# A hybrid decoder layer on 8 cores: FFN gate by the Silu table on ScalarE, attention moved beside the down pieces, RG-LRU steps spread over the gate and up pieces

## The diff under test

- The FFN gate: ScalarE applies Silu itself (`AF.Silu`); DVE's first multiply (SG) is gone, and what is left is one `tensor_tensor` (`ffn_prod`, lane "HD"). Bank G is now released by ScalarE (`f_a`).
- Attention of tile n starts at k = 22 in place of 17, so all nine steps stand beside down pieces 0, 2, ... 16. The transposes of its result go from down pieces 11 to 14, one each, to pieces 20 and 21, two each. `down_evac(T, 0)` is called in DVE's program after attention's step k = 27.
- The RG-LRU steps and the second LayerNorm have other places among the 22 pieces; the squares for the RMS norm lie in the convolution's tile, and their sum goes to k = 24 to 30.
- In the front DVE calls `side(4u+3)` ahead of `lru_second(u-1)`.
- The two copies of the key and value caches (992 KB each) are issued after the first loads of FFN weights, no longer before them.

```diff
-ATT_AT = 17
+ATT_AT = 22
-CONV = (0, 1, 8, 9)
-CAST = (1, 2, 9, 10)
-GATE = (2, 3, 10, 11)
-NEG = (3, 4, 11, 12)
-ROOT = (5, 13)
-SCAN = (6, 7, 14, 15)
-MIXL = (7, 8, 15, 16)
-SQ_ADD = (9, 16, 16)
-SUMS = 17
-LN2_STAT = (2, 2, 3, 4)
-LN2_ROOT = 5
-LN2_MUL = (5, 5, 11, 12)
-LN2_ADD = (10, 10, 13, 13)
-Y_STORE = (13, 14, 16, 17)
-X_LOAD = (16, 17, 19, 20)
+CONV = (1, 3, 10, 12)
+CAST = (2, 4, 11, 13)
+GATE = (3, 5, 12, 14)
+NEG = (4, 6, 13, 15)
+ROOT = (7, 16)
+SCAN = (8, 9, 17, 18)
+MIXL = (9, 10, 18, 19)
+SQ_ADD = (24, 25, 26)
+SUMS = ATT_AT + 8
+LN2_STAT = (2, 4, 5, 6)
+LN2_ROOT = 7
+LN2_MUL = (5, 7, 13, 14)
+LN2_ADD = (11, 11, 14, 16)
+Y_STORE = (15, 15, 18, 20)
+X_LOAD = (18, 19, 21, 21)
...
-                pe.wait_ge(*f_v[T, f - 2, "SG"])
+                pe.wait_ge(*f_a[T, f - 2])
...
                     if i % 2 == 0:
                         mix(n, NF + i // 2)
-                    if 11 <= i < 15:
-                        mix_transposes(n, i - 11)
+                    if i >= 20:
+                        mix_transposes(n, 2 * i - 40)
+                        mix_transposes(n, 2 * i - 39)
                 down(T, i)
...
-            ac.activation(sg[:, f % 2, :], ps[(2 * f) % 4][:, :], AF.Tanh, scale=0.5).then_inc(*f_a.tick(T, f))
+            ac.activation(sg[:, f % 2, :], ps[(2 * f) % 4][:, :], AF.Silu).then_inc(*f_a.tick(T, f))
...
                 side(4 * u + 2)
+                side(4 * u + 3)
                 if u:
                     lru_second(u - 1)
...
-                side(4 * u + 3)
...
-            stt(g, g, 1.0, ps[(2 * f) % 4][:, :], ALU.add, ALU.mult).then_inc(*f_v.tick(T, f, "SG"))
-            stt(hidT[:, f, :], g, 0.5, ps[(2 * f + 1) % 4][:, :], ALU.mult, ALU.mult).then_inc(*f_v.tick(T, f, "HD"))
+            ve.tensor_tensor(hidT[:, f, :], sg[:, f % 2, :], ps[(2 * f + 1) % 4][:, :], ALU.mult).then_inc(*f_v.tick(T, f, "HD"))
...
                 for k in range(NF, ATT_END):
                     mix(n, k)
+                    if k == NF + 5:
+                        down_evac(T, 0)
                 norm_var(n)
                 norms(n)
```

More of the change, by code:

```diff
@@ L254, in sq_of @@
     def sq_of(T, c):
+        if T > M0:
+            return slot_of(T, c).xc
         return gates[c] if c < 2 and T != SMP else slot_of(T, c).y1
@@ L355, in ssq_ps @@
     def ssq_ps(T):
-        return ps[5][0:NS, 0:8] if T == SMP else ps[6][:, 0:8]
+        return ps[5][0:NS, 0:8] if T == SMP else ps[6 if T == M0 else 4][:, 0:8]
     def bank_q(T, s):
@@ L413, in sum_sq @@
                 pe.wait_ge(*l_v[T, 3, "QA"])
+                if T > M0:
+                    pe.wait_ge(*a_a[T, 14, "EXP"])
                 for s in range(nsub):
-                    m = pe.matmul(ssq_ps(T)[:, 2 * s:2 * s + 2], gates[0][:, s * nt:(s + 1) * nt], ones_f[:, 0:2], start=True, stop=True)
+                    m = pe.matmul(ssq_ps(T)[:, 2 * s:2 * s + 2], sq_of(T, 0)[:, s * nt:(s + 1) * nt], ones_f[:, 0:2], start=True, stop=True)
             m.then_inc(*l_p.tick(T, "SSQ"))
@@ L624, in att_pv @@
                     pe.wait_ge(*a_v[n, s - 1, j, "SCL"])
-                elif j == 1 and n > M0:
-                    pe.wait_ge(*l_v[n, "RV"])
             pe.wait_ge(*a_v[n, it, "MSK"])
@@ L649, in mix @@
                     lru_gates(n, c)
-            if k == SUMS:
-                sum_sq(n)
             if ATT_AT <= k < ATT_AT + 8:
@@ L657, in mix @@
                 att_pv(n, 2 * (k - ATT_AT) - 1)
+            if k == SUMS:
+                sum_sq(n)
         def gate_up(T, f):
@@ L674, in gate_up @@
             if f >= 2:
-                pe.wait_ge(*f_v[T, f - 2, "SG"])
+                pe.wait_ge(*f_a[T, f - 2])
                 if last:
-                    pe.wait_ge(*f_v[SMP, f - 2, "SG"])
+                    pe.wait_ge(*f_a[SMP, f - 2])
             for k in range(8):
@@ L825, in xr_evac @@
                 ac.wait_ge(*l_a[T - 1, c, "HS"])
+                if T - 1 > M0:
+                    ac.wait_ge(*l_p[T - 1, "SSQ"])
             elif T == 0:
@@ L1021, in h_copy, with ffn_silu @@
                     psb[bank_ht(T, s)][:, :].rearrange("p (a b) -> p a b", b=128)[:, :, 0:nt]).then_inc(*o_a.tick(T, s, "HTC"))
-        def ffn_tanh(T, f):
+        def ffn_silu(T, f):
             ac.wait_ge(*f_p[T, f, "G"])
@@ L1031, in ffn_tanh @@
                     ac.wait_ge(*f_v[SMP, f - 2, "HD"])
-                ac.activation(sg_e(f), ps[4 + (2 * f) % 4][:, 0:NS], AF.Tanh, scale=0.5).then_inc(*f_a.tick(SMP, f))
+                ac.activation(sg_e(f), ps[4 + (2 * f) % 4][:, 0:NS], AF.Silu).then_inc(*f_a.tick(SMP, f))
         def mix(n, k):
@@ L1104, in act_program @@
                     late_norm(T - 1, k)
-                ffn_tanh(T, k)
+                ffn_silu(T, k)
             if n < TEND:
@@ L1202, in sq_add @@
                 ve.wait_ge(*l_v[T, c - 1, "QA"])
-            ve.tensor_tensor(gates[0], gates[0], sq_of(T, c), ALU.add).then_inc(*l_v.tick(T, c, "QA"))
+            ve.tensor_tensor(sq_of(T, 0), sq_of(T, 0), sq_of(T, c), ALU.add).then_inc(*l_v.tick(T, c, "QA"))
         def rstd_in(T):
@@ L1475, in ln_add, with ffn_prod @@
                 *o_v.tick(T, s, which, "ADD"))
[L1477 to L1478 removed]
+        def ffn_prod(T, f):
             ve.wait_ge(*f_a[T, f])
[L1480 removed]
+            ve.wait_ge(*f_p[T, f, "U"])
+            ve.tensor_tensor(hidT[:, f, :], sg[:, f % 2, :], ps[(2 * f + 1) % 4][:, :], ALU.mult).then_inc(*f_v.tick(T, f, "HD"))
             if is_last(T):
[L1482 removed]
                 ve.wait_ge(*f_a[SMP, f])
[L1484 to L1489 removed]
                 ve.wait_ge(*f_p[SMP, f, "U"])
[L1491 to L1492 removed]
+                ve.tensor_tensor(hid_e[:, f, :], sg_e(f), ps[4 + (2 * f + 1) % 4][:, 0:NS], ALU.mult).then_inc(*f_v.tick(SMP, f, "HD"))
         def down_evac(T, dh):
@@ L1595, in dve_program @@
                     late_norm(T - 1, k)
-                ffn_silu(T, k)
+                ffn_prod(T, k)
             if n < TEND:
@@ L1599, in dve_program @@
                     mix(n, k)
+                    if k == NF + 5:
+                        down_evac(T, 0)
                 norm_var(n)
                 norms(n)
[L1602 to L1605, removed]
+            else:
+                smp_evac(0)
+                down_evac(T, 0)
+                smp_evac(1)
+            down_evac(T, 1)
             if n < TEND:
@@ L1789, in sp_program @@
             x_load(M0, s)
-        sp.dma_start(out=ks[:, 0:124, :], in_=ck[:, 4:128, :]).then_inc(*d_out.tick("ksc"))
-        sp.dma_start(out=vs[:, 0:124, :], in_=cv[:, 4:128, :]).then_inc(*d_out.tick("vsc"))
         sp.wait_ge(*l_p[M0, "SSQ"])
@@ L1797, in sp_program @@
             dn_load(M0, i)
+        sp.dma_start(out=ks[:, 0:124, :], in_=ck[:, 4:128, :]).then_inc(*d_out.tick("ksc"))
+        sp.dma_start(out=vs[:, 0:124, :], in_=cv[:, 4:128, :]).then_inc(*d_out.tick("vsc"))
         for T in range(M0, TEND):
```

## The computation

```python
z = einsum('bsd,de->bse', x, w_in) + b_in            # D_MODEL 1024 -> 512+512+512+128+128
xr, gate, q, k, v = split(z)
xc = causal_conv(xr, width 4)                        # depthwise
r, i = sigmoid(xc @ w_a + b_a), sigmoid(xc @ w_x + b_x)      # 8 blocks of 64
a = exp(-8 * r * softplus(-lambda)); u = sqrt(1 - a*a) * (i * xc)
h_t = a_t * h_{t-1} + u_t                            # the RG-LRU
y_lru = gelu(gate) * h
y_attn = softmax attention, window 128, 8 heads, 2 kv heads, learned sinks, rotary q and k
mixed = concat[rms_norm(y_lru), rms_norm(y_attn)]
h1 = layer_norm(ALPHA * x + mixed @ w_out + b_out)
hid = silu(h1 @ w_gate) * (h1 @ w_up)                # D_FF 2816
h2 = layer_norm(ALPHA * h1 + hid @ w_down)
```

## The kernel as it stood

| | us |
|---|---|
| three runs, median (lowest to highest) | 1887.5 (1882.03 to 2045.38) |
| the profiled execution, its own time | 1887.38 |
| its span on the slowest core (core 1) | 1885.8 |
| spans of the 8 cores | 1871.3 to 1885.8 |
| front, to the first FFN piece | 0 to about 415 |
| one of the six like stages (T = 9 to 14) | 187.5 |
| of it: FFN pieces, down pieces, out_proj, proj | 105.5, 41.1, 13.8, 26.7 |
| last stage and tail (T = 15) | from about 1694 |

### Its profile

One profiled execution on the slowest core, in us unless ns is written; L12 is line 12 of the kernel. 1 busy time (PEld: TensorE's weight loads), 2 busy tenths in 40 slices (PEclk: granted clock), 3 DMA queues, 4 the chain that ended last, 5 costly groups with the idle time before them and its releaser, 6 DMA issues.

```text
span 1885.8 us, 27600 instructions; the slowest of 8 cores (1871.3 to 1885.8 us)
## 1 busy us (share of the span) xinstructions
PE 1605.4 (85%) x8282; PEld 727.8 (39%) x8282; DVE 1298.2 (69%) x2394; ACT 784.5 (42%) x1408; POOL 118.8 (6%) x82
## 2 busy tenths in 40 slices
PE   5666876589899889988998899889988998896994
PEld 2322332244344334433443344334433443343531
DVE  2684788587748974897489748874896489745525
ACT  3786786636315421542154215431643164313100
POOL 2200002000200010002000100020001000100000
PEclk9787897799999989999999899999999999997997
DMA  9999972714451545154415451545154415432532
GB/s 167 147 135 120 121 101 76 98 53 139 152 139 34 162 155 136 34 168 151 133 40 170 146 130 41 167 150 128 46 172 145 123 46 170 146 104 63 180 91 82
DMA packets 92983, 224.50 MB, mean 119 GB/s; under 512 B 16708, under 2 KB 36292, under 8 KB 92104
## 3 DMA queue, kind: packets, MB, share of 16 engines
q1 hardware_dynamic: 63272, 180.82, 30.4%
q0 software_dynamic: 29568, 41.93, 17.9%
HBM read 246.88 MB, written 37.10 MB: 151 GB/s over the span
## 4 chain that ended last, share of the span: by engine, by line
PE 49%; DVE 24%; issue 17%; ACT 5%; DMA 4%; DVEq 1%; ACTq 0%; POOL 0%; POOLq 0%
PE ps L717 16%; PE ps L679 6%; PE ps L383 5%; PE ps L735 5%; PE ps L694 5%; DVE lt L1138 4%; DVE hs_sb L1138 3%; PE ps L392 3%; DVE bnst L1449 3%; DVE lt L1184 3%; DMA xh<-xpreT 2%; PE ps L424 2%; DVE xh L1138 2%; DVE lt L1196 1%; PE ps L616 1%
## 5 line engine op out<-in xcount | busy, mean ns | idle before, releaser
L679 PE MATMUL ps<-h1T,wgu 128*128 128x512 bf16 x1408 | 356.2, 395 | 48.2 <-DVE hs_sb L1138 46.8
L694 PE MATMUL ps<-h1T,wgu 128*128 128x512 bf16 x1408 | 342.5, 383 | 0.0
L717 PE MATMUL ps<-wdn,hidT 128*128 128x512 bf16 x1408 | 318.0, 379 | 2.0 <-DVE hidT L1138 2.0
L679 PEld LDWEIGHTS ps<-h1T,wgu 128*128 128x128 bf16 x1408 | 133.6, 100 | 230.5 <-issue 103.6
L694 PEld LDWEIGHTS ps<-h1T,wgu 128*128 128x128 bf16 x1408 | 139.9, 99 | 171.1 <-issue 13.4
L717 PEld LDWEIGHTS ps<-wdn,hidT 128*128 128x128 bf16 x1408 | 131.9, 98 | 161.5 <-issue 17.1
L1027 ACT ACTIVATE hs_sb<-ps 128x512 f32<-128x512 f32 x176 | 104.2, 592 | 194.3 <-PE ps L679 126.6
L1138 DVE SCALAR_TENSOR_TENSOR xh<-xh,st,vrow_sb 128x1024 f32<-128x1024 f32 (+1 forms) x132 | 168.8, 1283 | 7.5 <-DVE st L1471 0.5
L1138 DVE SCALAR_TENSOR_TENSOR hs_sb<-hs_sb,ps 128x512 f32<-128x512 f32 x176 | 120.2, 683 | 65.5 <-ACT hs_sb L1027 49.3
L1138 DVE SCALAR_TENSOR_TENSOR xh<-xh,ps 128x512 f32<-128x512 f32 (+1 forms) x66 | 41.0, 682 | 171.2 <-PE ps L717 122.7
L1138 DVE SCALAR_TENSOR_TENSOR hidT<-hs_sb,ps 128x512 bf16<-128x512 f32 x176 | 121.0, 688 | 38.2 <-DVE hs_sb L1138 22.8
(11 more groups left out here) (234 smaller groups left out, 2103.3 us busy)
## 6 DMA issues: line engine op xcount, KB each, us to landing
wgu<-wgu_b SPq DMA_DIRECT2D x176, 512.0 KB, 3.9
wdn<-wdn_b SPq DMA_DIRECT2D x176, 256.0 KB, 2.8
xh<-xmain SPq DMA_DIRECT2D x32, 512.0 KB, 5.1
yp<-xh SPq DMA_DIRECT2D x32, 512.0 KB, 5.3
wgu_b<-w_gu POOLq DMA_DIRECT2D x6, 1536.0 KB, 54.5
xh<-xpreT POOLq DMA_DIRECT2D x8, 1024.0 KB, 39.2
hidT<-xmainT POOLq DMA_DIRECT2D x8, 1024.0 KB, 10.2
vrow_sb<-vrow SPq DMA_DIRECT2D x1, 3204.0 KB, 26.2
```

The costliest lines, as they stand in the source:

```text
L679: m = pe.matmul(bG[:, :], wgu[:, sl, 0, k, :], h1T[:, k, :], start=k == 0, stop=k == 7)
L694: m = pe.matmul(bU[:, :], wgu[:, sl, 1, k, :], h1T[:, k, :], start=k == 0, stop=k == 7)
L717: m = pe.matmul(ps[s][:, :], hidT[:, f, s * 128:(s + 1) * 128], wdn[:, i % 4, f2, :], start=f == 0, stop=f == NF - 1)
```

## Timing with the edit

The kernel now needs 6.0% less time.

The changed kernel took 1767.0 us (median; the kernel before 1885.5 beside it), a ratio of 0.9402 with an interval of 0.9357 to 0.9448. The forecast was 1772, range 1739 to 1830.

The account below looks back on a forecast made before the run. DVE's queue was taken to bound the FFN, with two dependent multiplies a piece. Six like stages 97 us, T = 8 8 and the front 10 make 115 off 1887.4: 1772 us; forecast 1739 to 1812, range 1739 to 1830.

Parts of the forecast that it names:

- The like stage: Each of six similar mixing stages: 19.3 us won from waits and slow clock, less 1.0, 0.4 and 1.7: 16.2 us.
- down(11): Down piece where PE waits for banks that DVE evacuates after masks and a division: 1.7 us lost, ends 0 and 4.
- The front's half: Before the stages, DVE's masks ahead of scans would save half of 20.9 us of PE waits: 10, ends 3 and 21.
- Table loads: On ScalarE, 4 gate and 2 root steps switch tables twice each: 12 loads of 1.28 us, no drain seen.
- The steps are off PE's path by about 0.9 us: ScalarE's gate step takes 6.0 us; PE comes back for the bank after 6.9 us.
- if Tanh needs a third load, 1.6 a stage: With a third table load a ScalarE gate step takes 7.3 us; 0.4 a step shows, 1.6 a stage.
- the rival in which ScalarE becomes the bound: Table switches cost more than priced; from 0.4 us more the margin is gone; at 1.4 more, 1850 us; chance 0.07.
- Spread steps: RG-LRU steps spread over FFN pieces: 14.0 us of PE waits and 5.3 of slow clock go, 19.3 a stage.
- weight loads: Rival: FFN weight loads become the bound; landing in 8 us in place of 3.9 gives 1828 us; chance 0.06.
- Attention beside the down pieces: Moved at no cost by itself, two new waits; rival: 0.9 us on each of nine steps, 1829 us, chance 0.06.
- X_LOAD "as no change": GpSimd's adds of loaded blocks move from pieces 16 to 20 to 18 to 21, again beside two scans: no change.
- The clock: Rival: PE bounds everywhere and a current limiter lowers its clock; at the front's 0.84, 1989 us; chance 0.05.

Follow-up runs that it names:

- silu_only: The kernel before with only the new gate (Silu on ScalarE, a single product on DVE): 1849.5 us, ratio 0.9804.
- order_only: The changed kernel with the old gate put back (tanh on ScalarE, two multiplies on DVE): 1825.8 us, ratio 0.9673.
- old_steps: The changed kernel with the RG-LRU, LayerNorm, store and load steps at their old pieces: 1809.3 us, ratio 0.9590.
- cast_ahead: The kernel of old_steps with ScalarE's cast for the next gate step issued ahead of the previous channel's gate step: 1846.9 us, ratio 0.9784.
- att_20: The changed kernel with attention and the additions of squares two pieces earlier, attention starting beside FFN pieces 20 and 21: 1808.4 us, ratio 0.9587.

## Review

### Why the prediction held, point by point

**What bounds the kernel** was read rightly: two multiplies a piece with other steps between them in DVE's queue. silu_only and order_only each take one half of this away, and each gives a part.

**The like stage.** Forecast 16.2 us, measured 17.6. The waits went as listed, and the FFN's clock is 1.00. The new waits in the FFN were 0.4 where I had put 1.0, and down(0)'s is 0.4, as forecast. At down(11) 1.7 us are lost, as forecast: 5.25 us from 851.24 to 856.49, where the 16 matmuls of two pieces take 3.55 elsewhere (842.57 to 846.12). Not foreseen was some 0.3 to 0.4 more at the transposes behind `out_proj` in two stages of six (1.0 and 1.1 us; 0.7 in the other four, as before). What the forecast lacks is spread over two terms: from one stage before (T = 9, core 1) to one after (T = 10, core 2) PE's idle time fell from 15.2 to 3.1 us, 12.1 where the sum has 14.0 - 3.1 = 10.9, and its busy time for the same matmuls from 172.9 to 166.8, 6.1 where the sum has 5.3 for the clock.

**The sum.** On the slowest core of each profile (core 1 before, core 2 after) the parts are: front 5.8 (forecast 10), T = 8 9.9 (8), the six other mixing stages 106.3 (97), the last 0.0 (0); together the 121.9 between the spans, where 115 was forecast. The stages were sized too low and the front too high, so the total came nearer than its parts, which is luck.

**The front's half** was too large, 10 us against 5.8 on the slowest cores and some 5 in the means above, and what kept the rest is another thing than the one given. I had scans standing behind steps that wait for PE. On core 1 PE's 23.0 us of waits for masks are gone; in their place it waits for ScalarE's exponentials, 11.0 where there had been 1.4, and 5.4 more for M0's:

```profile
PE ps L462 <- ACT pg_sb L921: 11.0, 4, 4.9
...
PE ps L620 <- ACT pg_sb L983: 5.4, 3, 4.9
```

Why these come late was not tried.

**Table loads.** Forecast 12 or 13 in an FFN, of 1.28 us with no drain: 13, with the first of attention 14. Mis-sized was the margin. "The steps are off PE's path by about 0.9 us" holds for the bank of Silu (0.85 at the narrowest gate step), but the nearest user is the next cast, with 0.34. So "if Tanh needs a third load, 1.6 a stage" was too little: a load more, with its 0.21 us of square root, cost 5.4. And the rival in which ScalarE becomes the bound was nearer than its 0.4 us made it. It did not come to that because tanh and Silu run from one table.

**Spread steps, weight loads, attention.** The wait for casts is gone, because a piece now lies between two gate steps (old_steps, cast_ahead). Weight loads landed in 4.1 us against the earlier trace rows's 3.9, with one wait of 0.8 in 1000 us on core 2 (560 to 1560). Attention beside the down pieces costs PE no wait except at down(0) and down(11). X_LOAD "as no change" held, but by little. GpSimd's additions meet products of the RG-LRU in the changed kernel, and only in some stages a scan: in the stage shown two products took 2.60 and 2.48 us where two others take 0.69, and the 0.2 us that PE waits for a product of the FFN stands behind one of them. No mask of its main stages took more than 0.43 us on core 2 (0.69 on any core); two pieces earlier they took up to 2.56. Two counts of the text are off without weight in the sum: the casts stand one piece behind their convolution, not two, and four of the nine attention steps stood beside down pieces before, not three.

**The clock.** PE is busy for 825 of 840 us (560 to 1400), at a granted clock of 1.00. The rule cited from the Trainium skill, "TensorE: Matmul & The Clock Gate", Part 1, which would have lowered it on a die with several busy cores, did not act in this profiled execution; the lower level shows behind waits, as in the rows of att_20 and cast_ahead.

### What to carry to other kernels

When an engine's queue is the bound, take an operation out of it and move its neighbours apart too: here the cheaper gate, the attention moved out and the spread steps gave a third of a stage's gain each, taken in that order. For the room that an in-order engine has, look for the nearest user of anything in its queue, not for the user of the step that you change: here it was the cast behind the gate step, 0.34 us away, where the bank had 0.85. And where a step is put ahead of another in a queue, look first when its own input is there: a step that stands and waits holds up all behind it.

### What the runs showed of the hardware

Tanh and Silu follow each other on ScalarE without a table load; Exp and Sqrt behind them each take one, of 1.28 us, and the next activation starts 1.29 to 1.30 us after the load does. DVE's masks on operands in SBUF take 0.43 us alone and up to 2.58 beside GpSimd's adds:

```profile
L1511 DVE TENSOR_TENSOR pg_sb<-pg_sb,maskp_sb x128: 410/426/2579, 271.1 to 1566.4; 128x512 bf16<-128x512 bf16 x128
```

(att_20, core 2: least, middle and longest duration in ns.) On core 2 of the changed kernel, whose masks do not meet the adds, the same row has 415/426/427, but two RG-LRU products do meet them:

```profile
L1201 DVE TENSOR_TENSOR lt<-pg_sb,lt 128x512 f32<-128x512 f32 x2 | 5.1, 2540 | 0.0
L1201 DVE TENSOR_TENSOR lt<-gg_sb,lt 128x512 f32<-128x512 f32 x2 | 1.4, 693 | 0.0
```

A product with one operand in PSUM, at 828.73 on the same core, took its usual 0.69 us while GpSimd's adds ran from 826.17 to 830.82. By the Trainium skill, "SBUF — State Buffer", "Who interferes with whom", a DVE instruction with two inputs in SBUF contends with a GpSimd instruction that reads SBUF, and one with at most one, outside the two-port modes, does not; the rows agree.
